# Values stationary in two attentions, and the denominators spread by a product

## The edit

In B and C the values become the stationary operand and the transposed probabilities the moving one. A unit's two heads go to the two halves of the partitions of the bank, so the outputs come with features on partitions. The reciprocals of the sums (on VectorE, after unit 5 for t = 0 and after unit 7 for t = 1) are spread over the partitions by eight products per query tile, with a reciprocal column broadcast to 64 columns as stationary operand and the identity as moving one; ScalarE copies the result to SBUF. These products stand after the transposes of units 3 and 7. One VectorE multiplication per tile writes the outputs to where the projection reads them. `out_rows`, the transposes `oB` and `oC` and their copies are gone. The probabilities of B move to the place of those of A.

```diff
         for j in range(NA + LAG_PT):
             if 0 <= j - LAG_PT:
                 ORDER.append(f"p{NA + j - LAG_PT}")
+            if j - LAG_PT in (3, 7):
+                ORDER.append(f"sB{(j - LAG_PT) // 4}")
...
-                nm, hw = (1, 2 * HD) if s == 0 else (2, HD)
-                for m in range(nm):
-                    h = b * nm + m
-                    for kt in range(t + 1):
-                        ins = pe.matmul(bank[:, hw * h:hw * h + hw], pt[:, (base + j) % 2, m * (t + 1) + kt, :],
-                                        z[:, kt, vcol + hw * h:vcol + hw * h + hw], start=(kt == 0), stop=(kt == t))
+                hw = 2 * HD
+                for kt in range(t + 1):
+                    if s == 0:
+                        ins = pe.matmul(bank[:, hw * b:hw * b + hw], pt[:, (base + j) % 2, kt, :],
+                                        z[:, kt, vcol + hw * b:vcol + hw * b + hw], start=(kt == 0), stop=(kt == t))
+                    for m in range(2) if s else ():
+                        col = vcol + HD * (2 * b + m)
+                        ins = pe.matmul(bank[64 * m:64 * m + 64, P * b:P * b + P], z[:, kt, col:col + HD],
+                                        pt[:, (base + j) % 2, m * (t + 1) + kt, :], start=(kt == 0), stop=(kt == t),
+                                        skip_group_check=True)
                 ins.then_inc(pv_done, 1)
+
+            def denominators(base, s, t):
+
+                pe.wait_ge(sums_inv, 2 * (s - 1) + t + 1)
+                bank = pass_bank(f"s{'ABC'[s]}{t}")
+                for b in range(4):
+                    for m in range(2):
+                        at = 32 + 2 * (base + 4 * t + b) + m
+                        ins = pe.matmul(bank[64 * m:64 * m + 64, P * b:P * b + P], small[:, at:at + 1].to_broadcast([P, 64]),
+                                        ident, start=True, stop=True, skip_group_check=True)
+                ins.then_inc(tr_done, 1)
...
                         att_pt(base, j - LAG_PT, *units[j - LAG_PT])
+                        if units[0][0] and j - LAG_PT in (3, 7):
+                            denominators(base, units[0][0], (j - LAG_PT) // 4)
...
             out_proj(0, 0, 3, True)
-            for t in range(TT):
-                tr_unit(f"oB{t}", [htok[:, t, 512 + P * b:512 + P * b + P] for b in range(4)], [(o_ready, 3 + t)])
-            pe.wait_ge(tr_ev, U["oB1"] + 1)
+            pe.wait_ge(o_ready, 4)
             for b in range(4):
                 out_proj(0, 1, b, False)
...
+            def invert_sums(base, t):
+
+                dve.wait_ge(expd, base + 4 * t + 4)
+                su = small[:, 32 + 2 * (base + 4 * t):40 + 2 * (base + 4 * t)]
+                dve.reciprocal(su, su).then_inc(sums_inv, 1)
+
+            def out_columns(name, sums_, t, bank, pv, first):
+
+                dve.wait_ge(pv_done, pv)
+                dve.wait_ge(tr_ev, U[f"{name}{t}"] + 1)
+                dve.tensor_tensor(hT[:, first:first + 4, P * t:P * t + P], bank[:, :].rearrange("p (b q) -> p b q", b=4),
+                                  sums_, ALU.mult).then_inc(o_ready, 1)
+                dve.wait_ge(o_ready, (3 if first else 5) + t)
...
             for j in range(NA):
                 softmax_unit(NA, j, *B_UNITS[j], sc_sb, prob_b)
-            out_rows(NA, 0, B5, NA + 4, 512)
+                if j == 5:
+                    invert_sums(NA, 0)
+            invert_sums(NA, 1)
+            out_columns("sB", sums_b, 0, B5, NA + 4, 4)
             s5_matrices()
-            out_rows(NA, 1, B4, NA + 8, 512)
+            out_columns("sB", sums_b, 1, B4, NA + 8, 4)
...
                         att_pt(base, j - LAG_PT, *units[j - LAG_PT], pt)
+                        if units[0][0] and j - LAG_PT in (3, 7):
+                            t = (j - LAG_PT) // 4
+                            if t:
+                                act.wait_ge(o_ready, (3, 5)[units[0][0] - 1])
+                            tr_evac(f"s{'ABC'[units[0][0]]}{t}", (sums_b, sums_c)[units[0][0] - 1], 4)
```

More of the change, by code:

```diff
@@ L240, in build @@
         idxT = c(4, TOK)
+        sums_b = qkT0[:, 0:2].rearrange("p a b -> p (a b)").rearrange("p (b q) -> p b q", b=4)
         selb = c(TT, TOK)
@@ L246, in build @@
         prob_a = htok[:, :, 512:1024].rearrange("p u (m c) -> p u m c", m=2)
-        prob_b = hT[:, 4:8, :].rearrange("p (a b) c -> p a b c", a=2)
+        prob_b = prob_a
         ikrep = c(TT, P)
@@ L257, in build @@
         tmp16_1 = c(2, 16, 16)
+        sums_c = tmp16_1.rearrange("p a b c -> p (a b c)").rearrange("p (b q) -> p b q", b=4)
         sqs1 = c(16, HD)
@@ L346, in build @@
         pv_done, o_ready = sem("pv_done"), sem("o_ready")
+        sums_inv = sem("denominators_inverted")
         wout_done, x_upd = sem("wout_done"), sem("x_updated")
@@ L454, in build @@
                 ORDER.append("ada1c0")
-        ORDER += ["oB0", "oB1", "ct0", "ct1", "k0", "bt0", "bt1", "bt2", "bt3", "ada1r1", "ada1c1",
+        ORDER += ["ct0", "ct1", "k0", "bt0", "bt1", "bt2", "bt3", "ada1r1", "ada1c1",
                   "ada1r2", "ada1c2", "C0", "C1", "C2", "C3"]
@@ L459, in build @@
                 ORDER.append(f"p{N0 + j - LAG_PT}")
-        ORDER += ["oC0", "oC1"]
+            if j - LAG_PT in (3, 7):
+                ORDER.append(f"sC{(j - LAG_PT) // 4}")
         U = {name: u for u, name in enumerate(ORDER)}
@@ L1113, in second_layer @@
                 out_proj(1, 1, 3, True)
-                for t in range(TT):
-                    tr_unit(f"oC{t}", [htok[:, t, P * b:P * b + P] for b in range(4)], [(o_ready, 5 + t)])
-                pe.wait_ge(tr_ev, U["oC1"] + 1)
+                pe.wait_ge(o_ready, 6)
                 for b in range(4):
@@ L1380, in combine_unit @@
                 tell(attn_ready)
-            def out_rows(base, t, bank, pv, first):
-                dve.wait_ge(pv_done, pv)
[L1385 to L1389, removed]
+            def invert_sums(base, t):
[3 more added lines that the diff above has]
+            def out_columns(name, sums_, t, bank, pv, first):
+                dve.wait_ge(pv_done, pv)
+                dve.wait_ge(tr_ev, U[f"{name}{t}"] + 1)
+                dve.tensor_tensor(hT[:, first:first + 4, P * t:P * t + P], bank[:, :].rearrange("p (b q) -> p b q", b=4),
+                                  sums_, ALU.mult).then_inc(o_ready, 1)
+                dve.wait_ge(o_ready, (3 if first else 5) + t)
             def out_rows_a(t, pv):
@@ L1857, in _ @@
                 softmax_unit(16, j, s, b, t, sc_sb1, prob1)
+                if j == 5:
+                    invert_sums(16, 0)
                 if j == 3:
@@ L1862, in _ @@
                     dve.tensor_tensor(hT[:, 4:8, :], gy, vv[:, 1], ALU.mult).then_inc(yo_ready, 1)
-            out_rows(16, 0, OB[0], 20, 0)
-            out_rows(16, 1, OB[1], 24, 0)
+            invert_sums(16, 1)
+            out_columns("sC", sums_c, 0, OB[0], 20, 0)
+            out_columns("sC", sums_c, 1, OB[1], 24, 0)
             residual(1, 0)
@@ L1928, in att_exp @@
                 act.wait_ge(negmax, u + 1)
-                if j >= 2:
+                if u >= 2 and u != N0 and u != N0 + 1:
                     act.wait_ge(tr_done, U[f"p{u - 2}"] + 1)
@@ L2143, in _ @@
             attention(NA, B_UNITS, sc_sb, prob_b, PT, after=beside_b)
-            for t in range(TT):
-                tr_evac(f"oB{t}", hT[:, 4:8, P * t:P * t + P], 4)
             moe(0)
@@ L2187, in _ @@
             attention(N0, L1_UNITS, sc_sb1, prob1, PT1, before=last_values)
-            for t in range(TT):
-                tr_evac(f"oC{t}", hT[:, 0:4, P * t:P * t + P], 4)
             moe(1)
```

## What the kernel has to compute

```python
def even_mixer(h, w_in, w_out, ...):
    ...
    o_a = diff_attention(aq, ak, av, lam, lam_init, a_subln)
    ...
    o_b = dsa_attention(bq, bk, bv, iq, ik, iw)      # softmax(masked scores) @ v, 8 heads
    return jnp.concatenate([o_a, o_b], axis=-1) @ w_out

def odd_mixer(h, w_in, w_out, ...):
    ...
    o_c = moba_attention(cq, ck, cv)                 # softmax(masked scores) @ v, 8 heads
    ...
    y = y * jax.nn.sigmoid(y @ glu_w + glu_b)
    return jnp.concatenate([o_c, y], axis=-1) @ w_out

x = x + g1[:, None, :] * y
h = rms_norm(x) * (1.0 + sc2[:, None, :]) + sh2[:, None, :]
x = x + g2[:, None, :] * hier_moe(h, ...)
```

## Where the time went without the edit

| | |
|---|---|
| median of 3 runs | 1320.52 us (1319.51 to 1321.03) |
| the profiled execution's own time | 1317.99 us |
| its span | 1316.1 us |
| PE busy | 1234.8 us (94%) |
| PE weight loads busy | 705.8 us (54%) |
| DVE busy | 372.7 us (28%) |
| ACT busy | 221.9 us (17%) |
| DMA | 502.13 MB, mean 382 GB/s |
| chain that ended last | PE 68%; DMA 21%; DVE 7%; issue 2%; ACT 1% |

### Its profile

The page is one execution under the profiler, slowest core; times in us unless marked ns, Lnnn a source line. Parts: engine busy times, 40 slices in busy tenths (PEclk is TensorE's granted clock), DMA queues, the critical chain, the costliest instruction groups (busy, mean ns, idle before and its releaser), DMA issues.

```text
span 1316.1 us, 18963 instructions
## 1 busy us (share of the span) xinstructions
PE 1234.8 (94%) x8045; PEld 705.8 (54%) x8045; DVE 372.7 (28%) x914; ACT 221.9 (17%) x501; POOL 116.3 (9%) x147
## 2 busy tenths in 40 slices
PE   5999999999999999989988999999999999999987
PEld 3444467655555555544545457755555555555444
DVE  3574873401011010101015983430101111111002
ACT  1313442301101110101010024230101010010001
POOL 2002000220030030030000010010000000000000
PEclk9999999999999999999999999999999999999999
DMA  9985787899999999999999873799999999999994
GB/s 363 408 340 149 282 358 287 353 428 427 428 426 427 428 429 425 428 428 428 428 423 410 329 292 138 312 378 418 428 427 426 428 426 427 428 427 427 427 429 191
DMA packets 54809, 502.13 MB, mean 382 GB/s; under 512 B 5104, under 2 KB 6392, under 8 KB 23616
## 3 DMA queue, kind: packets, MB, share of 16 engines
q1 hardware_dynamic: 50832, 493.05, 90.1%
q0 software_dynamic: 2304, 5.11, 1.3%
q10 hardware_dynamic: 1584, 2.69, 0.5%
HBM read 493.47 MB, written 7.36 MB: 381 GB/s over the span
## 4 chain that ended last, share of the span: by engine, by line
PE 68%; DMA 21%; DVE 7%; issue 2%; ACT 1%; SPq 0%; POOL 0%; DVEq 0%; ACTq 0%; POOLq 0%; PEldq 0%
PE B L902 25%; PE B L920 14%; DMA ring<-in_moe_w 9%; PE A L930 7%; DMA both<-in_moe_w 5%; PE A L822 4%; PE B L726 4%; DMA work<-in_moe_w 3%; PE B L739 2%; PE B L669 2%; DMA ring<-in_ada_w 2%; PE B L633 2%; DMA work<-packed_rows 1%; DVE work L1573 1%; PE B L1064 1%
## 5 line engine op out<-in xcount | busy, mean ns | idle before, releaser
L902 PE MATMUL B<-ring,work 128*64 128x256 f32 x2592 | 308.1, 391 | 11.3 <-DMA ring<-in_moe_w 11.2
L902 PEld LDWEIGHTS B<-ring,work 128*64 128x64 f32 x2592 | 181.1, 135 | 127.7 <-issue 15.9
L920 PE MATMUL B<-ring,work 128*64 128x512 f32 x880 | 199.2, 595 | 4.5 <-DMA ring<-in_moe_w 3.7
L1567 DVE TENSOR_TENSOR work<-work,B 128x256 f32<-128x256 f32 x64 | 39.5, 617 | 576.2 <-PE B L902 576.2
L930 PE MATMUL A<-work 128*128 128x256 f32 x512 | 118.1, 384 | 15.9 <-DVE work L1573 15.9
L920 PEld LDWEIGHTS B<-ring,work 128*64 128x64 f32 x880 | 61.2, 136 | 109.5 <-issue 96.2
L930 PEld LDWEIGHTS A<-work 128*128 128x128 f32 x512 | 94.8, 190 | 35.3 <-issue 23.8
L1992 ACT COPY work<-B 64x512 f32<-64x512 f32 x64 | 37.2, 581 | 451.9 <-PE B L920 451.9
L1573 DVE COPY work<-B 64x512 f32<-64x512 f32 x64 | 43.7, 683 | 194.7 <-PE B L920 194.7
L2271 POOL COPY work<-work 128x512 f32 x60 | 36.9, 615 | 690.1 <-PE B L902 645.7
L1984 ACT ACTIVATE work<-B 128x256 f32<-128x256 f32 x64 | 24.5, 383 | 320.9 <-PE B L902 320.9
(11 more groups left out here) (308 smaller groups left out, 1074.1 us busy)
## 6 DMA issues: line engine op xcount, KB each, us to landing
ring<-in_moe_w SPq DMA_DIRECT2D x136, 2048.0 KB, 25.7
work<-in_moe_w SPq DMA_DIRECT2D x25, 2048.0 KB, 26.4
ring<-in_ada_w SPq DMA_DIRECT2D x24, 2048.0 KB, 19.6
both<-in_moe_w SPq DMA_DIRECT2D x19, 2048.0 KB, 30.4
early<-in_moe_w SPq DMA_DIRECT2D x10, 2048.0 KB, 24.9
ring<-in_ev_w_in SPq DMA_DIRECT2D x6, 2048.0 KB, 18.0
ring<-in_od_w_in SPq DMA_DIRECT2D x4, 2048.0 KB, 18.9
ring<-in_ev_w_out SPq DMA_DIRECT2D x2, 2048.0 KB, 16.6
```

Of the source, the lines that this page charges most:

```text
L902: ins = pe.matmul((B5, B6)[m][64 * h:64 * h + 64, FH * m:FH * m + FH], xs[:, k, :], w[:, k, :].rearrange("p (q h j) -> p h q j", h=2, j=2) ...
L920: ins = pe.matmul(B7[64 * m:64 * m + 64, :], hidTb[:, k % 2, k // 2, :], w[:, k, 512 * m:512 * m + 512], start=(k == 0), stop=(k == KF - 1))
L1567: dve.tensor_tensor(hid[:, :].rearrange("p (j q) -> p q j", j=2), silu_a[:, 0:FH].rearrange("p (q j) -> p q j", j=2), B6[:, FH:FF].rearran ...
```

## Forecast, written ahead of the run

The experts' weight stream was taken to set the end, its gaps closing with each projection's second half. Per layer, 2.7 + 1.0 - 0.9 - 1.6 = +1.2 us (B) and 1.9 + 1.0 - 0.9 - 1.6 = +0.4 (C): 1322.1 us, range 1318.8 to 1325.5.

## On the chip

About level: a run takes 0.31% more time than it did.

The changed kernel takes 1324.88 us (median of 6 runs, 1320.61 to 1325.87), the kernel before 1319.97 us in the same comparison. The ratio is 1.0031, with a 95% interval of 1.0017 to 1.0046: slower by 4.9 us by the medians and by 4.1 us by the ratio. The profiled execution took 1323.38 us, its span is 1321.6 us against 1316.1 us.

The account below looks back on a forecast made before the run.

Parts of the forecast that it names:

- the loop behind the first denominators: In attention, score 6 waits for VectorE's unit 5, reciprocal and added products: 2.7 us later in B, 1.9 us in C.
- the shorter value products: Values as 64-column stationary operands: a unit of eight falls from 1.00 to 0.55 us, sparing 0.9 us for units 6 and 7.
- the shift at the projection's second half: Once per layer, when TensorE ends the output projection's second half is what counts; its whole shift reaches the kernel's end.
- The removed transposes and copies: Between the output projection's first and second halves: their removal saves 1.6 us per layer.
- The denominators: Added sets of 16 products spreading the reciprocals, 1.0 us by estimate; the second set, beside the projection, costs TensorE 1.0 us.
- The other side: Loop slack absorbs most of the first wait and short products are cheaper: about 1317.5 us; faster by over 0.2%, chance 0.14.

## Looking back

### Why the prediction was right in time and direction, and where its sum was off

The changed kernel took 1324.88 us, inside the range of 1318.8 to 1325.5 us and near its upper end, and slower, as forecast, by 4.9 us where the sum had 1.6 us. The prediction had given 0.53 to a time within 0.2% of before and 0.33 to a slower one; it was the slower one that came, at 0.31%. That the time lay inside the range owes more to the width of the range than to the sum, in which two terms were mis-sized: the loop behind the first denominators by 3.1 us and the shorter value products by 0.7 us, both the same way.

**The main cause.** The kernel is slower because TensorE stands idle in front of the denominators of the first query tile, 1.80 us in attention B and 3.58 us in attention C, and runs at half clock behind that. These products stand ahead of the scores of unit 6 and wait for a reciprocal that VectorE takes only after unit 5. With nothing changed but the reciprocal, taken one unit earlier on VectorE in B and two in C, the kernel fell from 1.0031 to 0.9981 times the time of before, each in its own comparison, which is 0.50%, or 6.6 us. With the wait alone put into the kernel before, that kernel went to 1.0059 times its time. The Trainium skill, TensorE: Matmul & The Clock Gate, section "Step-by-step: what each phase is for", says that matmuls stay in program order and that only weight loads are pulled ahead. The trace agrees: the scores of unit 6, which needed nothing from VectorE's reciprocal, did not begin before the denominators had run.

**That the shift at the projection's second half counts: right in the main.** The prediction took the whole shift of that point to the end. From the scores of unit 5 to there the changed kernel is 3.21 us longer in B (28.64 against 25.43) and 2.45 us in C (29.10 against 26.65), 5.7 us together; the medians differ by 4.9 us and the spans by 5.5 us. In the other four kernels these two stages together changed by -1.2 us (reciprocals earlier), +7.5 (the wait alone), +7.8 (wait filled for twice its length) and +2.8 us (for its length), against -2.5, +7.8, +8.0 and +5.0 us by the ratios of the whole kernels (and 4.1 us for the changed one); each of the five sums lies within its ratio's interval. That two traces match to 0.2 us is partly luck: on the way the difference was not constant. In the profiled executions it was 3.3 us at the second half of the projection in B, 6.2 us at the scores of unit 5 in C and 8.7 us at the second half there, of which 3.2 us were then given back in the second layer. Some 1.4 us of either drift, the further loss of 2.9 us in the first layer and the return of 3.2 us in the second, is half clock at 32 transposes, which came in the first layer in the changed kernel and in the second in the kernel before.

**The removed transposes and copies, 1.6 us in each layer: right.** The second half now follows the first without a gap, 64 products in 14.08 us, where 1.59 us lay between them before (202.06 to 203.65).

**The denominators, 1.0 us: right.** Sixteen products took 1.09 us, and the next instruction began after 0.92 us (181.19 to 182.11). The Trainium skill, TensorEngine Tiling (Array Packing), section "Theoretical Speedup", gives up to twice the rate for stationary operands of 64 columns. The trace has 0.058 us a product of 128 columns here, near half of the 0.11 us of full-width products with 256 columns scaled to 128.

**The shorter value products: right in direction, too large in size.** Eight of them took 0.84 us until the next instruction before (189.74 to 190.58) and take 0.54 to 0.59 us now, so units 6 and 7 spare 0.55 us and not 0.9. The prediction had subtracted the new start-to-start time from an old duration that held the tail of the last product as well.

**The loop behind the first denominators, 2.7 us in B and 1.9 us in C: the step that failed.** From the scores of unit 5 to the first part of the projection it is longer by 4.24 us in B (11.81 against 7.57) and 3.48 us in C (12.27 against 8.79). The wait was foreseen: it is 1.80 us in B, and 3.58 us in C. The clock was not. Behind each wait the granted clock shows 0.58 and 0.52 for 3.8 and 3.4 us, against 1.00 in the kernel before, and eight transposes took 1.97 us instead of 1.04. With TensorE kept busy through the wait by products that nobody reads, for as long as it had been idle, the clock stayed at 1.00 and the loop was 2.89 us longer in B (10.46 against 7.57) and 1.99 us in C (10.78 against 8.79): within 0.2 us of what the prediction had for the wait, the products and the copy. The missing 1.35 and 1.49 us, which the prediction had at nothing, are half clock. The Trainium skill, TensorE: Matmul & The Clock Gate, section "What's actually happening", has the array's clock gated to one of two rates, 1.2 or 2.4 GHz, where activity releases the gate; the trace agrees, with full clock before the idle time and half behind it, and full clock when the idle time was filled.

**What is not settled.** The changed kernel with its wait filled, for as long as TensorE had been idle, was shorter by 2.8 us in these stages but not in its median, 1.0038 (1.0019 to 1.0058) against 1.0031 of the changed kernel. So the clock's part is shown for the stage alone (in one profiled execution of each kernel), and the whole wait (with the clock) for the kernel.

**The other side.** The strongest way to a faster kernel was said to be slack in the loop with cheaper products, 1317.5 us. The loop had no such slack, but with the reciprocals taken earlier the kernel reached 1318.38 us against 1320.17 us: the change is worth about 2 us once its wait is away (0.1 to 5.0 us by the interval).

### What to carry to other kernels

On an engine that works in program order, a small product is worth as much care for when its operand comes as for what it costs: ask which engine makes the operand, after which of its own units, and what stands behind the product in the queue. In this kernel moving one reciprocal of 0.20 us on VectorE was worth 0.50%, more than the 0.19% that the rest of the change gained. In a sum, put a price on the half clock that can follow an idle stretch of TensorE as well, here 1.35 and 1.49 us, and take start-to-start times from both sides of a comparison.

### What the runs showed of the hardware that was not expected

- Idle times of TensorE of 1.51, 1.80, 3.25 and 3.58 us were each followed by half clock. The length of that did not follow the idle time: 3.8 us (0.58) after 1.80 us, 3.4 us (0.52) after 3.58 us, and 7.6 us (0.57) after 3.25 us. Nor does the idle time in front decide alone: in the kernel before, 1.77 us ahead of the transposes of packed rows in the first layer was followed by full clock, and in the changed kernel 2.43 us ahead of those in the second.
- Half clock also came at other places, and not at the same ones in each kernel. The 32 transposes of packed rows in the first layer took 2.84 + 1.09 us in the profiled execution of before and 5.38 us in that of the changed kernel; in the second layer it was the other way round. The kernel before with the wait added went as the kernel before does, and the changed kernel with its reciprocals earlier as the changed kernel does; why is not shown. From the chains that ended last, in order of time, first the kernel before, then the changed kernel:

```profile
252.10 2.84 PE A L879 x24
254.98 1.09 PE A L879 x8
...
875.42 5.38 PE A L879 x32
```

```profile
246.67 9.36 DMA work<-packed_rows
256.03 0.04 issue
256.07 5.38 PE A L902 x32
261.45 3.58 PE B L943 x16
...
884.01 2.84 PE A L902 x24
886.89 1.09 PE A L902 x8
```

- The times of one kernel go with its mean granted clock. The kernel before took 1314.33 us at a clock of 0.998 and 1325.44 us at 0.991 (in another comparison), a spread of 0.8% with nothing changed. A difference of one or two us between kernels here needs many runs, or a stage in the trace.
